# Splitting the first forget tile around the index scores, and shorter GpSimd sums, in a hybrid attention block

### What is the reference?

```python
proj = h @ w_in[layer]
cq, k, v, ki, wi, rq, rf, ri, rg, gates = jnp.split(proj, IN_POINTS, axis=-1)
cq = rmsnorm(cq, q_norm_w[layer])
q = (cq @ w_uq[layer]).reshape(B, S, N_ATTN_HEADS, ATTN_HEAD_DIM)
qi = (cq @ w_uq_idx[layer]).reshape(B, S, N_IDX_HEADS, IDX_HEAD_DIM)
...
logits = jnp.einsum('bqhd,bsd->bqhs', qib, ki) * idx_scale
score = jnp.einsum('bqhs,bqh->bqs', jax.nn.relu(logits), wib)
score = jnp.where(causal[None], score, -jnp.inf)
_, idx = lax.top_k(score, k_sel)
...
f = lb + (1.0 - lb) * jax.nn.sigmoid(f_raw)      # hgrn2, f_raw = rf
qq = jax.nn.silu(q_raw)                          # q_raw = rq
```

### Which lines change?

- The two last loads of late modulation weights go to slots 2 and 3 instead of 4 and 5.
- Half of the first forget tile is done before the index queries, the other half (into bank 7) between the scores of the short blocks (2, 3) and of the long blocks (4 to 7).
- The scores of blocks 2 and 3 go head pair by head pair, between the index queries that they need, in six banks; the long blocks use three double banks.
- ScalarE instead of VectorE scales the turned latents. One product of the attention queries follows each long pair of scores (two make a half); ScalarE copies a half out after every second pair.
- GpSimd makes rests of 1,024 columns as two operations of 512, and so the sums of `down_combos`. The rest of the first recurrent query tile follows the last mask.
- `choose` does its pieces one slot earlier from slot 3 on.

```diff
--- before.py
+++ after.py
@@ -457,7 +457,7 @@
     for n in LATE_STEPS:
         if n % 8:
             t = n - n // 8 - 1
-            s = t % 9 if t < 21 else 4 + (t - 21) % 5
+            s = t % 9 if t < 21 else (4, 5, 6, 7, 8, 2, 3)[t - 21]
             SLOT_OF[n], STEP_BEFORE[n] = s, last_step.get(s)
             last_step[s] = n
 
@@ -522,6 +522,10 @@
         return ring_buf[:, s].rearrange("p k c -> p (k c)"), e_hi[e % 2][:, :], e_lo[e % 2][:, :]
 
     SCORED = list(range(TOPK // P, NT))
+    SCORE_PAIRS = [(b, hp) for hp in range(NIH // 2) for b in SCORED[:2]] + [(b, hp) for b in SCORED[2:] for hp in range(NIH // 2)]
+    SHORT = 2 * (NIH // 2)
+    SCORE_LAST = [2 * max(p for p, (a, _) in enumerate(SCORE_PAIRS) if a == b) + 2 for b in SCORED]
+
     S_WO = KD
     S_FF = S_WO + 2 * KD
     ST_DN = 2 * KD
@@ -544,6 +548,14 @@
 
         dve.wait_ge(hi_ready, i * per + (n + 1))
         dve.tensor_tensor(w_lo[n % 2][:, :], raw[:, n % 4, :], w_hi[n % 2][:, :].bitcast(F32), ALU.subtract).then_inc(lo_ready, 1)
+
+    def score_psum(i):
+
+        return bank[i % 6] if i < 2 * SHORT else pp[1 + (i - 2 * SHORT) % 3]
+
+    def query_step(p):
+
+        return divmod(p - SHORT, 2)
 
     def split_product(out, pairs, start=True, stop=True):
 
@@ -946,6 +958,9 @@
                 name = E_NAMES[e]
                 raw_tile, hi, lo = split_views(name)
                 pool.wait_ge(e_hi_ready, e + 1)
+                if name[0] != "a":
+                    pool.tensor_tensor(lo[:, 0:HALF], raw_tile[:, 0:HALF], hi[:, 0:HALF].bitcast(F32), ALU.subtract)
+                    lo, raw_tile, hi = lo[:, HALF:SEQ], raw_tile[:, HALF:SEQ], hi[:, HALF:SEQ]
                 pool.tensor_tensor(lo, raw_tile, hi.bitcast(F32), ALU.subtract).then_inc(e_lo_ready, 1)
 
         split_rests("kk", "ki")
@@ -954,12 +969,12 @@
         split_rests(("a", 0), ("rf", 0))
 
         for n, b in enumerate(SCORED):
-            if n == 1:
-                split_rests(("rq", 0), ("rq", 0))
-            pool.wait_ge(sc_added, NIH * (n + 1))
+            pool.wait_ge(sc_added, SCORE_LAST[n])
             diag = W[b][:, b * P:(b + 1) * P]
             pool.affine_select(out=diag, in_=diag, compare_op=ALU.is_ge, fill=NONCAUSAL, base=0,
                                pattern=[[-1, P]], channel_multiplier=1).then_inc(sc_masked, 1)
+
+        split_rests(("rq", 0), ("rq", 0))
 
         def forget(h):
 
@@ -1009,11 +1024,12 @@
                 for j in range(2):
                     pool.wait_ge(spilled[j], 16 * 4)
                 pool.wait_ge(mod_read, 5)
-            pool.tensor_tensor(dn_mixed[0], rows2[:, 1, :].rearrange("p (c d) -> p c d", c=2), rows2[:, 0, :].rearrange("p (c d) -> p c d", c=2),
-                               ALU.subtract).then_inc(dn_summed, 1)
+            pool.tensor_tensor(dn_mixed[0][:, 0, :], rows2[:, 1, 0:HALF], rows2[:, 0, 0:HALF], ALU.subtract)
+            pool.tensor_tensor(dn_mixed[0][:, 1, :], rows2[:, 1, HALF:D], rows2[:, 0, HALF:D], ALU.subtract).then_inc(dn_summed, 1)
             if f:
                 pool.wait_ge(dn_stored[1], 16 * f)
-            pool.tensor_tensor(dn_mixed[1], rows2[:, :, 0:HALF], rows2[:, :, HALF:D], ALU.add).then_inc(dn_summed, 1)
+            pool.tensor_tensor(dn_mixed[1][:, 0, :], rows2[:, 0, 0:HALF], rows2[:, 0, HALF:D], ALU.add)
+            pool.tensor_tensor(dn_mixed[1][:, 1, :], rows2[:, 1, 0:HALF], rows2[:, 1, HALF:D], ALU.add).then_inc(dn_summed, 1)
             if f:
                 pool.wait_ge(dn_stored[2], 16 * f)
             pool.tensor_tensor(dn_mixed[2][:, 0, :], rows2[:, 0, 0:HALF], rows2[:, 1, HALF:D], ALU.add).then_inc(dn_summed, 1)
@@ -1271,13 +1287,18 @@
             act.activation(wi[:, t, :], ps[:, 384:392], ACT.Copy, scale=(NIH ** -0.5) * (HD ** -0.5)).then_inc(ks_read, 1)
         act.wait_ge(mean_ready, 3)
         act.activation(rstd[:, 16:24], ss[:, 24:32], ACT.Sqrt).then_inc(root_ready, 1)
+        for n in range(4):
+            kk, hf = divmod(n, 2)
+            act.wait_ge(cqt_full, n + 1)
+            act.activation(cqT[:, kk, hf * HALF:(hf + 1) * HALF], bank[2 + n], ACT.Copy, scale=vcol[:, V_QN + kk:V_QN + kk + 1]).then_inc(cqt_free, 1)
+        evac(G_RF0, sgT[0][:, 0:HALF], bank[G_RF0 % 2], ACT.Sigmoid)
         act.wait_ge(ada_summed, 25)
-        for m in range(4):
+
+        def index_query(m):
+
             for hf in range(2):
                 act.wait_ge(qi_full, 2 * m + hf + 1)
                 act.activation(qiT[:, m, hf * HALF:(hf + 1) * HALF], bank[6 + hf], ACT.Copy).then_inc(qi_free, 1)
-        for hf in range(2):
-            evac(G_RF0 + hf, sgT[0][:, hf * HALF:(hf + 1) * HALF], bank[hf], ACT.Sigmoid)
 
         spills = [0]
 
@@ -1296,20 +1317,26 @@
             act.dma_start(dst, over[n % 2]).then_inc(spilled[n % 2], 16)
 
         qD = q_d.rearrange("(m p) t -> m p t", p=P)
+        index_query(0)
+        index_query(1)
         act.wait_ge(ada_summed, len(LATE_STEPS) + 2)
-        i = 0
-        for b in SCORED:
+        for p, (b, hp) in enumerate(SCORE_PAIRS):
             n = P * (b + 1)
-            for h in range(NIH):
+            if p == SHORT:
+                evac(G_RF0 + 1, sgT[0][:, HALF:SEQ], bank[7], ACT.Sigmoid)
+            for i in (2 * p, 2 * p + 1):
                 act.wait_ge(sc_full, i + 1)
                 if i >= 2:
                     act.wait_ge(sc_added, i - 1)
-                act.activation(relu_buf[i % 2][:, 0:n], pp[i % 4][:, 0:n], ACT.Relu).then_inc(sc_relu, 1)
-                i += 1
-                if i == 12:
-                    split_to(E[("rq", 0)])
-        for x in range(8):
-            to_dram(G_UQ + x, ACT.Copy, qD[x // 2, :, (x % 2) * HALF:(x % 2 + 1) * HALF], over=spill_q)
+                act.activation(relu_buf[i % 2][:, 0:n], score_psum(i)[:, 0:n], ACT.Relu).then_inc(sc_relu, 1)
+            if p in (1, 3):
+                index_query(2 + p // 2)
+            if p == 20:
+                split_to(E[("rq", 0)])
+            if p >= SHORT:
+                x, k = query_step(p)
+                if k:
+                    to_dram(G_UQ + x, ACT.Copy, qD[x // 2, :, (x % 2) * HALF:(x % 2 + 1) * HALF], over=spill_q)
 
         def rfq(h):
             for k, (dst, f) in enumerate(((sgT[h % 2], ACT.Sigmoid), (rqT[h % 2], ACT.Silu))):
@@ -1809,23 +1836,28 @@
         pe.wait_ge(mod_read, 2)
         token_major(0, "a", LORA + P + NIH)
 
-        def one_tile(name, g0):
+        def half_tile(name, g, hf):
 
             e = E[name]
             pe.wait_ge(e_lo_ready, e + 1)
+            if g >= 2:
+                pe.wait_ge(pj_free, g - 1)
+            if g == G_RF0:
+                pe.wait_ge(ks_read, 1)
+            if g == G_RF0 + 1:
+                pe.wait_ge(qi_free, 8)
+            if g - G_RFQ[1] in (0, 1):
+                pe.wait_ge(ks_read, NT + 1 + g % 2)
+            cols = slice(hf * HALF, (hf + 1) * HALF)
+            split_product(bank[7 if g == G_RF0 + 1 else g % 2], [(e_hi[e % 2][:, k * P:(k + 1) * P], e_lo[e % 2][:, k * P:(k + 1) * P],
+                                                                  hT_hi[:, k, cols], hT_lo[:, k, cols]) for k in range(KD)]).then_inc(pj_full, 1)
+
+        def one_tile(name, g0):
+
             for hf in range(2):
-                g = g0 + hf
-                if g >= 2:
-                    pe.wait_ge(pj_free, g - 1)
-                if g - G_RF0 in (0, 1):
-                    pe.wait_ge(ks_read, g - G_RF0 + 1)
-                if g - G_RFQ[1] in (0, 1):
-                    pe.wait_ge(ks_read, NT + 1 + g % 2)
-                cols = slice(hf * HALF, (hf + 1) * HALF)
-                split_product(bank[g % 2], [(e_hi[e % 2][:, k * P:(k + 1) * P], e_lo[e % 2][:, k * P:(k + 1) * P],
-                                             hT_hi[:, k, cols], hT_lo[:, k, cols]) for k in range(KD)]).then_inc(pj_full, 1)
-
-        one_tile(("rf", 0), G_RF0)
+                half_tile(name, g0 + hf, hf)
+
+        half_tile(("rf", 0), G_RF0, 0)
         pe.wait_ge(cqn_ready, 1)
         for n in range(4):
             kk, hf = divmod(n, 2)
@@ -1833,40 +1865,59 @@
         use("uqi")
         w_qi = ring_uq[ring.slot["uqi"]]
         pe.wait_ge(cqt_free, 4)
-        for m in range(4):
+
+        def index_query(m):
+
             for hf in range(2):
                 if m:
                     pe.wait_ge(qi_free, 2 * m + hf - 1)
                 whole(bank[6 + hf], [(w_qi[:, k, m * P:(m + 1) * P], cqT[:, k, hf * HALF:(hf + 1) * HALF]) for k in range(2)]).then_inc(qi_full, 1)
 
-        pe.wait_ge(qi_free, 8)
-        use("uq")
-        w_q = ring_uq[ring.slot["uq"]]
-
-        def query_half(x):
-
-            m, hf = divmod(x, 2)
-            g = G_UQ + x
-            pe.wait_ge(pj_free, g - 1)
-            whole(bank[g % 2], [(w_q[:, k, m * P:(m + 1) * P], cqT[:, k, hf * HALF:(hf + 1) * HALF]) for k in range(2)]).then_inc(pj_full, 1)
-
-        for p, (b, hp) in enumerate([(b, hp) for b in SCORED for hp in range(NIH // 2)]):
+        def score_pair(p):
+
```

(54 more changed lines are left out.)

### What did one profiled run look like?

One profiled execution on the slowest core, in us unless ns is written; L12 is line 12 of the kernel. 1 busy time (PEld: TensorE's weight loads), 2 busy tenths in 40 slices (PEclk: granted clock), 3 DMA queues, 4 the chain that ended last, 5 costly groups with the idle time before them and its releaser, 6 DMA issues.

```text
span 1636.0 us, 21137 instructions
## 1 busy us (share of the span) xinstructions
PE 1541.1 (94%) x7287; PEld 1209.9 (74%) x7287; DVE 1152.1 (70%) x1808; ACT 742.2 (45%) x1214; POOL 633.0 (39%) x436
## 2 busy tenths in 40 slices
PE   4897899989999999899999988899999999999998
PEld 2693378778888878554688876688888888888886
DVE  4776899998485757777546668766666666846787
ACT  5324623145556555677302264433333333454545
POOL 1410157844344343554000024677666667600000
PEclk9999999999999999999999999999999999999999
DMA  9572067751121222202344440233333333495565
GB/s 327 182 291 65 31 235 262 259 172 54 50 71 34 77 65 92 76 1 53 109 150 154 155 154 26 88 105 103 116 96 96 105 101 96 159 366 194 194 193 180
DMA packets 161395, 218.36 MB, mean 133 GB/s; under 512 B 11678, under 2 KB 93721, under 8 KB 161308
## 3 DMA queue, kind: packets, MB, share of 16 engines
q1 hardware_dynamic: 153242, 200.45, 37.3%
q10 hardware_dynamic: 8066, 16.78, 2.7%
HBM read 161.09 MB, written 55.59 MB: 132 GB/s over the span
## 4 chain that ended last, share of the span: by engine, by line
PE 83%; DVE 9%; ACT 3%; issue 2%; SPq 1%; POOL 1%; DMA 0%; DVEq 0%; ACTq 0%; POOLq 0%
PE pp L551 23%; PE pp L553 23%; PE pp L552 23%; PE pp L1728 3%; PE pp L1905 3%; PE pp L1722 2%; DVE arena L2323 2%; PE pp L2049 2%; PE pp L1985 2%; SPq L694 1%; PE pp L1895 1%; DVE h_raw L2293 1%; DMA arena<-in_w_ada 0%; DVE cb_sum L2704 0%; ACT arena L1307 0%
## 5 line engine op out<-in xcount | busy, mean ns | idle before, releaser
L1101 POOL TENSOR_TENSOR wp_sum<-raw 128x512 f32<-128x512 f32 x105 | 148.4, 1421 | 307.0 <-PE pp L553 305.7
L551 PE MATMUL pp<-cb_hi,wp_hi 128*128 128x512 f32 x616 | 242.2, 393 | 16.5 <-DVE wp_lo L2692 10.5
L552 PE MATMUL pp<-cb_lo,wp_hi 128*128 128x512 f32 x616 | 241.1, 391 | 0.0
L553 PE MATMUL pp<-cb_hi,wp_lo 128*128 128x512 f32 x616 | 241.0, 391 | 0.0
L2692 DVE TENSOR_TENSOR wp_lo<-wp_sum,wp_hi 128x512 fp32r<-128x512 f32 x110 | 126.2, 1149 | 142.1 <-ACT wp_hi L1550 141.9
L949 POOL TENSOR_TENSOR e_lo<-arena,e_hi 128x1024 fp32r<-128x1024 f32 (+1 forms) x38 | 96.7, 2546 | 220.2 <-ACT e_hi L1192 220.2
L551 PE MATMUL pp<-hT_hi,e_hi 128*128 128x512 f32 x416 | 168.3, 405 | 7.3 <-POOL hT_lo L941 5.9
L2345 DVE TENSOR_SCALAR_CACHE_REDUCE arena<-arena,bound 128x384 bf16<-128x384 f32 (+2 forms) x192 | 169.5, 941 | 0.7
L553 PE MATMUL pp<-hT_hi,e_lo 128*128 128x512 f32 x416 | 164.3, 395 | 0.0
L552 PE MATMUL pp<-hT_lo,e_hi 128*128 128x512 f32 x416 | 164.2, 395 | 0.0
L1550 ACT ACTIVATE wp_hi<-wp_sum 128x512 fp32r<-128x512 f32 x110 | 69.3, 632 | 187.9 <-POOL wp_sum L1101 187.9
(11 more groups left out here) (279 smaller groups left out, 3455.2 us busy)
## 6 DMA issues: line engine op xcount, KB each, us to landing
arena<-in_w_ada SPq DMA_DIRECT2D x48, 512.0 KB, 8.1
hid_in<-hidden_combos SPq DMA_DIRECT2D x77, 256.0 KB, 3.2
arena<-in_w_in SPq DMA_DIRECT2D x33, 512.0 KB, 3.9
raw<-down_combos SPq DMA_DIRECT2D x55, 256.0 KB, 2.7
arena<-in_w_ffn_down SPq DMA_DIRECT2D x11, 1024.0 KB, 6.7
down_combos<-arena SPq DMA_DIRECT2D x22, 512.0 KB, 5.3
raw<-in_w_ffn_up SPq DMA_DIRECT2D x22, 512.0 KB, 4.6
hidden_combos<-hid_sum SPq DMA_DIRECT2D x22, 512.0 KB, 3.6
```

Of the source, the lines that this page charges most:

```text
L551: nc.tensor.matmul(out, ah, bh, start=start and k == 0, stop=False)
L552: nc.tensor.matmul(out, ah, bl, start=False, stop=False)
L553: last = nc.tensor.matmul(out, al, bh, start=False, stop=stop and k == len(pairs) - 1)
L1101: pool.tensor_tensor(wp_sum[n % 4], ff_weight(p, m, a), ff_weight(p, m, b), op).then_inc(sum_ready, 1)
```

### How fast was the old version?

| what | value |
|---|---|
| time, median of 3 | 1640.69 us (1638.81 to 1641.12) |
| the profiled execution: time, span | 1637.89 us, 1636.0 us |
| busy share: TensorE, VectorE, ScalarE, GpSimd | 94%, 70%, 45%, 39% |
| first forget tile on TensorE, from the timeline | 113.0 to 124.0 us |
| VectorE's sums of the scores, from the timeline | 146.9 to 198.1 us |
| 200 to 220 us: VectorE, GpSimd busy | 19.69 and 3.35 us, 49 VectorE instructions |
| 220 to 240 us: VectorE, GpSimd busy | 19.69 and 15.37 us, 39 VectorE instructions |

### What was predicted before the run?

TensorE and VectorE were taken to bound the time in turn up to the recurrence. TensorE gains 20 us, VectorE 17; the smaller, less about 1 us for shifted pieces, gives 16 us: 1624.5 us, range 1617 to 1633.

### Did it help?

New time over old: 0.9913, so faster.

The changed kernel takes 1625.99 us (median of four runs, 1622.92 to 1628.40) against 1640.86 us for the kernel before on the same chip. The ratio is 0.9913, with a 95% interval of 0.9898 to 0.9929: 14.9 us less. The profiled execution took 1622.92 us.

The account below looks back on a forecast made before the run.

Parts of the forecast that it names:

- both chains have to shrink: Up to the recurrence: TensorE and VectorE bound the time in turn, so both must reach it earlier, by 20 and 17 us.
- VectorE is busy without a gap from the first score sum on: Scores and search: VectorE works without idle time from 146.91 us through the search and ends last before the recurrence.
- halves of 1.3 us: Search rounds: GpSimd operations cut in half save VectorE about 0.7 us in some 17 loaded rounds, 12 us.
- The sums were to start near 131 us: Scores: moving half a forget tile, two index queries and the sigmoid's table and copies starts sums there instead of 146.91 us.
- to end about 5 us earlier: End of the scores: about 5 us gained, after the other half tile returns as a gap and long blocks lose some 3 us.
- the loss in the long blocks: Scores of the long blocks: three buffers with ScalarE's query copies cost some 3 us.
- 10.57 us of query products: TensorE behind the scores: these products leave the path into gaps of the score phase, saving 10.57 us.
- The prediction counted 20 us: TensorE's way to the recurrence: 4.2 us of wait, 10.57 of query products and 5 from earlier scores.
- the 17 of the sum: VectorE reaches the recurrence 17 us earlier: about 5 us from the scores and 12 from the search.
- the shifted pieces: Pieces of work moved by the change: they cost about 1 us of the gain, leaving 16 us.
- The bad case: Long blocks: 16 pairs in series take 87 us, 42 later than now, less the 12, for 1671 us; slower given 0.03.

### Why was the prediction right, and where its sum was not?

Forecast were 1624.5 us, in a range of 1617 to 1633, and 16 us of gain; measured were 1625.99 us and 14.9 us.

**The main cause.** Two engines reached the first product of the recurrence almost together before the change: VectorE at 364.7 us, TensorE 4.2 us earlier. The change shortened VectorE's chain by 12.4 us and TensorE's by 9.1, and that product now starts at 352.4 us, with TensorE waiting only 0.9 us. Both halves of the change are needed. With the new order alone the kernel took 1635.4 us, and TensorE waited 12.3 us for VectorE; with the short GpSimd operations alone it took 1634.99 us, and VectorE was 8.9 us too early for TensorE. The ratios are 0.9973 and 0.9971 alone, 0.9913 together. The prediction said that both chains have to shrink; that was right. Its reading that VectorE is busy without a gap from the first score sum on was too strong: in the scores VectorE was busy for 44.8 of 51.2 us, and only in the search nearly always (164.3 of 166.6).

**VectorE's small operations.** The prediction said that the two operations on six columns at the end of a search round end only when GpSimd's running operation does, so that halves of 1.3 us save about 12 us. They went from 1431 and 828 ns to 857 and 583 ns. Over the whole stretch from the first count to the recurrence they take 28.5 us instead of 40.4, 11.9 us less; as a scan of 1,024 columns takes 3.34 us there instead of 2.29, the stretch fell from 166.6 to 155.7 us, by 10.9. The Trainium skill says on the page "SBUF — State Buffer", section "Who interferes with whom", that VectorE and GpSimd share one pair of ports, that an instruction of VectorE in a two-port mode and one of GpSimd block each other for the whole instruction, whoever issues first, and that a `tensor_scalar` that also writes out its accumulator is not among those that take the pair. The trace agrees in what comes of it, though no run here shows the mode: in the search the small operations took up to 2.32 us beside GpSimd operations of 2.4 us and up to 1.22 us beside those of 1.3, against 0.17 us without load, and the counts, which write an accumulator, take 611 ns in both kernels. It does not go on like this: with GpSimd's operations cut to 256 columns, about 0.74 us each, one small operation stood for 8.61 us, through a row of eleven of them. So "until the running operation ends" fits the sizes that the prediction dealt with, and not shorter ones.

**The scores.** The sums were to start near 131 us and to end about 5 us earlier. They started at 133.0 instead of 146.9, but the search began only 1.5 us earlier: this is the step that failed, for two reasons.

The larger one is the loss in the long blocks, put at 3 us and blamed on three buffers together with ScalarE's query copies. It was 6.4 us (43.5 instead of 37.1). What the prediction put at nothing is TensorE's own time: it let 10.57 us of query products go into gaps as if these had room for them. All eight halves are 16 products, 1.05 us each in the gaps, 16.9 us, beside some 26 us of scores, and that is 43 us; TensorE was busy for 40.81 of the 41 us from 153 to 194. The buffers are a second limit at nearly the same height: with the products moved behind the scores and three double banks the long blocks still took 42.3 us, as a pair of scores waits for the first relu of the pair before (2.04 + 1.01 us and the gaps between, 3.09 us a pair in the last block), and with a fourth double bank as well 37.4. ScalarE's copies were not tried by themselves.

The smaller one is that the first forget tile began 2.7 us later, at 115.66 us instead of 112.99. About 1.1 us of this is a price of the change that the prediction left out: TensorE waits there for GpSimd's rest, and its two halves take 4.1 us where one operation took 3.0. The other 1.6 us lie ahead of it and are no effect that these traces show: two executions with the same instructions up to there reached that rest at 111.53 and 107.99 us. Counted from the first forget tile, the search began 4.2 us earlier.

**TensorE.** The prediction counted 20 us: 4.2 of wait, 10.57 of query products and 5 from the earlier scores. TensorE was ready 13.3 us before the old start of the recurrence (351.57 against 364.84 us). 3.5 us are missing since the scores ended late. Another 3.4 us went to the products of the late modulation behind the scores, 5.34 + 5.40 us now and 3.63 + 3.68 before: the granted clock was 0.73 and 0.64 there, and 1.00 before. That this comes from the new order is not shown: with the short GpSimd operations alone, TensorE's order as before, the last of these products took 5.38 us too.

**Why the sum still came out.** VectorE gained 12.4 us (1.5 by the scores, 10.9 in the search), not the 17 of the sum, which less a microsecond for the shifted pieces of the search was to leave 16. What closed the gap was in no term: before the change TensorE's wait of 4.2 us was followed by a granted clock of 0.61, and the first two groups of the recurrence took 5.04 us; without that wait they take 2.85. That returns 2.2 us and makes 14.6, of the 14.9 between the spans of the two profiles; no loss by the shifted pieces shows. The 16 us were thus too much from the scores and too little from the clock, and that the two errors nearly cancel was luck.

**The other side.** The bad case was a serial run of all 16 long pairs, for 1671 us. It did not come: VectorE's sums and ScalarE's relu stay beside TensorE's work, so that the long blocks lost 6.4 us and not 42. Its 2.56 us for a pair were also read where TensorE ran slowly (the granted clock was 0.81 from 161 to 170 us); in the changed kernel, at 1.00, a pair took 1.28 to 2.04 us.

### What carries over to other kernels?

Where two engines reach a meeting point within a few microseconds of each other, price a change on both chains and take the later one: either part alone gives little. Before moving work into the gaps of a pipeline, add it to what the engine does there already, and count the buffers that it takes away: here TensorE's own work, 43 us where the blocks had taken 37, and three double banks for four would each alone take back 5 to 6 of the 10.57 us that the filled gaps gave; four banks with the work left behind took 1624.01 us, no more than the change. When single traces are compared, count from an event ahead of the change: here two executions of the same instructions were 3.5 us apart ahead of the scores. A small operation of VectorE in a dependent chain can cost as much as the GpSimd operation beside it, so look at the mean of the smallest groups and not only at the largest.

### What did the runs show of the hardware that was not expected?

- Shorter GpSimd operations help VectorE only up to a point. At 1,024, 512 and 256 columns the two small operations of a round took 2259, 1440 and 1555 ns together (1431 + 828, 857 + 583, 1034 + 521). In quarters one of them stood for 8.61 us while GpSimd ran operations of about 0.74 us back to back, and started again only when that row had ended; what decides who comes next was not tried.
- TensorE's clock fell with TensorE shown busy: in the changed kernel it was 0.64 in a window in which TensorE was busy for 5.00 of 5.00 us, behind 32 products of a single column each. In the kernel before, the same products ran at 1.00. Neither the short idle time of 0.97 us ahead of them in the changed kernel nor the new order is needed: with the short GpSimd operations alone the 32 products came, as before the change, directly behind dense query products, and the clock was 0.76 from 212 to 219 us with TensorE busy for 7.00 of 7.00 us. What decides stays open.
